# Two gather-attention units of a hybrid decoder step placed one slot earlier in the schedule

## The diff under test

Sample units 1 (G = 0, e = 0) and 4 (G = 1, e = 0) have all their parts one slot earlier. Nothing else is touched: the instructions, their shapes and the buffers are the same, only their order in `plan` differs.

```diff
         sample_units = [(G, e) for G in range(2) for e in (None, 0, 2)]
-        BASE = (0, 3, 6, 9, 12, 15)
+        BASE = (0, 2, 6, 9, 11, 15)
         SAMPLE_PARTS = {"keys": -1, "scores0": 0, "scores1": 1, "turn": 2, "values": 3, "output": 4}
```

## The computation

```python
m, st = _mixer_sample(_rms(hs, norm_mix_pre[l]), lp, cache_cmp_kv[l], cache_slc_kv[l], page_table,
                      cache_win_kv[l], state_rg_h[l], state_rg_conv[l])
# inside, for each branch (selected: gk, gv are the chosen 64-row blocks; window: the last 512 rows)
s = jnp.einsum('bthgd,bhtkld->bthgkl', q_r, gk) * scale
p = _masked_softmax(s.reshape(bsz, t, N_KV, GROUP, k_sel * SLC_BLOCK), ms).reshape(s.shape)
o_slc = jnp.einsum('bthgkl,bhtkld->bthgd', p.astype(gv.dtype), gv)
s = jnp.einsum('bthgd,bshd->bthgs', q_r, kw) * scale
p = _masked_softmax(s, mw)
o_win = jnp.einsum('bthgs,bshd->bthgd', p.astype(vw.dtype), vw)
return gates[..., 0:1] * o_cmp + gates[..., 1:2] * o_slc + gates[..., 2:3] * o_win
```

## The kernel as it stood

| | |
|---|---|
| time, median of 3 runs | 2140.31 us (2139.47 to 2140.62) |
| the profiled execution's own time | 2140.62 us |
| its span in the trace | 2138.8 us |
| TensorE (PE) busy | 2041.5 us (95%) |
| VectorE (DVE) busy | 954.6 us (45%) |
| ScalarE (ACT) busy | 461.2 us (22%) |
| GpSimd (POOL) busy | 504.9 us (24%) |
| share of PE in the chain that ended last | 86%, of DVE 8% |
| granted TensorE clock, mean | 0.973 |
| attention of layer 0, of layer 1 | from about 328 to 510 us, from about 1375 to 1555 us |

### One profiled run, no edit

One profiled execution on the slowest core, in us unless ns is written; L12 is line 12 of the kernel. 1 busy time (PEld: TensorE's weight loads), 2 busy tenths in 40 slices (PEclk: granted clock), 3 DMA queues, 4 the chain that ended last, 5 costly groups with the idle time before them and its releaser, 6 DMA issues.

```text
span 2138.8 us, 30665 instructions
## 1 busy us (share of the span) xinstructions
PE 2041.5 (95%) x11930; PEld 1657.8 (78%) x11930; DVE 954.6 (45%) x1945; ACT 461.2 (22%) x1034; POOL 504.9 (24%) x646
## 2 busy tenths in 40 slices
PE   7999997888999999999999999888899999999997
PEld 6789885556888888888887988755588888888885
DVE  4464336672453154154346623377615521522524
ACT  3340013332211011012225211133322111100111
POOL 2000213433212032033300022154411321311312
PEclk9999997999999999999999999989999999999998
DMA  9404432440322232233621062514312322222211
GB/s 278 102 1 149 158 129 92 165 144 7 91 79 79 72 86 79 69 89 99 167 77 32 11 217 92 195 52 187 89 40 62 97 75 79 83 70 79 87 31 48
DMA packets 246639, 205.24 MB, mean 96 GB/s; under 512 B 26808, under 2 KB 232352, under 8 KB 244064
## 3 DMA queue, kind: packets, MB, share of 16 engines
q1 hardware_dynamic: 231680, 126.13, 20.6%
q0 software_dynamic: 14816, 77.15, 9.9%
HBM read 197.09 MB, written 14.48 MB: 99 GB/s over the span
## 4 chain that ended last, share of the span: by engine, by line
PE 86%; DVE 8%; ACT 2%; issue 2%; SPq 1%; POOL 0%; DMA 0%; DVEq 0%; ACTq 0%
PE ps L388 47%; PE ps L880 24%; PE ps L508 6%; PE ps L509 6%; PE ps L569 2%; PE ps L557 1%; DVE ov L1840 1%; DVE ps L2013 1%; DVE ar L2067 1%; PE ps L597 0%; ACT ov L1500 0%; DVE ov L1852 0%; DVE ts L1692 0%; SPq L994 0%; ACT hT L1500 0%
## 5 line engine op out<-in xcount | busy, mean ns | idle before, releaser
L388 PE MATMUL ps<-ov,wr 128*128 128x272 f32 x1024 | 240.8, 393 | 0.0
L880 PE MATMUL ps<-ar,w 128*128 128x272 f32 x960 | 226.5, 393 | 0.0
L388 PEld LDWEIGHTS ps<-ov,wr 128*128 128x128 f32 x1024 | 194.1, 190 | 39.3
L388 PE MATMUL ps<-hT,wr 128*128 128x272 f32 x896 | 212.7, 395 | 0.6 <-ACT ov L1432 0.6
L880 PEld LDWEIGHTS ps<-ar,w 128*128 128x128 f32 x960 | 182.6, 190 | 37.4
L388 PEld LDWEIGHTS ps<-hT,wr 128*128 128x128 f32 x896 | 171.2, 191 | 36.8 <-issue 1.4
L388 PE MATMUL ps<-ov,ar 128*128 128x272 f32 x768 | 180.1, 393 | 2.0 <-DVE hT L2055 2.0
L388 PEld LDWEIGHTS ps<-ov,ar 128*128 128x128 f32 x768 | 145.7, 190 | 32.0 <-issue 2.4
L508 PE MATMUL ps<-ar,w 128*128 128x256 f32 (+1 forms) x576 | 166.1, 370 | 0.0
L509 PE MATMUL ps<-ar,w 128*128 128x256 f32 (+1 forms) x576 | 164.7, 368 | 0.0
L388 PE MATMUL ps<-hT,ar 128*128 128x272 f32 x640 | 151.5, 393 | 0.8 <-ACT ov L1432 0.6
(11 more groups left out here) (359 smaller groups left out, 3064.9 us busy)
## 6 DMA issues: line engine op xcount, KB each, us to landing
wr<-in_ffn_w_in SPq DMA_DIRECT2D x53, 512.0 KB, 3.7
ar<-in_ffn_w_in SPq DMA_DIRECT2D x43, 512.0 KB, 3.7
wr<-in_ffn_w_down SPq DMA_DIRECT2D x27, 512.0 KB, 4.0
ar<-in_ffn_w_down SPq DMA_DIRECT2D x21, 512.0 KB, 4.1
ar<-in_cache_win_kv POOLq DMA_DIRECT2D x4, 2048.0 KB, 8.2
out_s_win<-in_cache_win_kv SPq DMA_DIRECT2D x16, 508.0 KB, 8.0
wr<-in_w_in SPq DMA_DIRECT2D x14, 512.0 KB, 3.5
ar<-in_w_in SPq DMA_DIRECT2D x12, 512.0 KB, 3.5
```

The costliest lines, as they stand in the source:

```text
L388: mm = lambda o, a, b, st, sp: nc.tensor.matmul(o, a, b, start=st, stop=sp)
L880: j = nc.tensor.matmul(pst[:, b + i, 0:TH], w[:, k, :], rhs(k), start=first and k == 0, stop=k == 3, skip_group_check=True)
```

## A guess before measuring

No engine is full; PE walks a fixed order and idles waiting for DVE. Terms +3.3, +3 and -3 us make +3.3 us a layer, +6.6 for both, 2147 us; less one, 2146 us, between 2134 and 2156.

## Measured

New time over old: 1.0297, so slower.

The changed kernel took 2203.05 us (median; 2201.88 to 2205.96), against 2140.07 us for the kernel before, a ratio of 1.0297 with a 95% interval of 1.0282 to 1.0311. It is 63 us slower.

What follows compares the result with a forecast made beforehand.

Steps and rivals of the forecast that it cites:

- only idle time and clock can change: In the attention: no instruction is added or taken away, so only idle time and the clock can change.
- the early keys push VectorE's next maxima back: Slots 2 and 11: key transposes ahead of the row maxima make DVE slip by about 4.1 us and 4.7 us.
- 4.1, 1 and 3 us: Losses a layer: 4.1 us slip behind unit 1's keys, 1 us longer lower clock, 3 us for unit 4's keys.
- the lower clock behind it: Slot 2, unit 1: longer idle keeps PE at 1.2 GHz longer, 1 us; no such term for unit 4.
- the scores' new place: Units 1 and 4 on PE: the prediction gave no cost term for their scores standing earlier.
- the unit's turn with more PE work behind its scores gives back 1.5 us: Unit 1's own turn, with more PE work behind its scores, gives back about 1.5 us.
- its value product fills PE's idle in slot 14, 3 us: Mostly slot 14: unit 4's value product, about 3.7 us, lies ready where PE idled 4.2 us; estimated -3 us.
- The sum: Both units' losses and gains over the attention: +3.3 us a layer, +6.6 us for both layers, 2147 us.
- the 3.3 that were carried on: Unit 1's net loss as the prediction stated it: +3.3 us a layer.
- unit 4's keys act as unit 1's do: Slot 11: unit 4's keys likewise go ahead of the maxima; DVE slips 4.7 us, PE's wait for keys goes, +3 us.
- its loss is made good: Unit 4: +3 us for its early keys stands against -3 us for its value product filling PE's idle.
- the two credits: Gains counted: about 1.5 us from unit 1's turn and 3 us from unit 4's value product, mostly in slot 14.

## Review

### Why the prediction was wrong

The main cause of the 63 us: each of the two units that were moved forward makes PE wait long at two places in each layer (5.1 and 3.2 us for unit 1, 5.5 and 2.6 us for unit 4), and close behind each wait stands a long group of small-tile scores, which then runs wholly or in part at 1.2 GHz while VectorE waits for what comes behind it. In layer 0 PE idles 12.9 us more (25.1 to 38.0) and is busy 18.6 us longer on the same matmuls, because 92.0 us of the attention ran at the lower clock and not 44.5 us. With only the keys and the first half of the scores early the kernel took 2173.65 us (+32), with only the second half, turn and values early 2174.96 us (+33). A slot is one step of the schedule, here from the first row maximum of a prompt unit on VectorE to that of the next.

Point by point:

- **That only idle time and clock can change.** Right: 30665 instructions in both, and DVE, ACT and POOL busy as long as before.
- **That the early keys push VectorE's next maxima back, by 4.1 us in slot 2 and 4.7 us in slot 11.** Right. Slots 0 and 1 together grew by 4.4 us (19.6 to 24.0) and slot 10 by 5.0 us (5.5 to 10.5). PE's wait ahead of unit 0's turn went from 0.72 to 5.12 us, and over the end of slot 10 PE's wait ahead of the end of unit 3's turn went from 0.51 to 5.46 us. With nothing but the keys early the kernel took 2158.4 us, +17.7 us or 8.9 us a layer. The prediction's own terms for this were 4.1, 1 and 3 us, 8.1 together.
- **That the lower clock behind it is worth 1 us a layer for unit 1, and nothing for unit 4.** This is one step that failed. With the keys alone early it held: PE was busy 1.9 us longer over both layers. What stands behind the idle once the whole unit moves was not looked at: the first half of the unit's scores, 32 matmuls of 32x512 that take 3.6 us at full clock. In slot 2 and in slot 11 they took about 7 us, at a granted clock of 0.50. In slot 2 the clock was low ahead of the wait in both kernels (0.50 from 345 us on); before, it was back from 362.7 us, ahead of the scores, and now from 374.7 us, behind them. In slot 11 it fell with the wait. With the two idles filled by matmuls whose products nobody reads, the scores took 3.6 us in both places and the kernel 2184.98 us, 18 us less although PE does more. The Trainium skill, "TensorE: Matmul & The Clock Gate", in the section "HAM oscillation — how this bites in real kernels", tells of PE's waits, there for DMA, that put the clock down again and again, so that each following group starts cold, and prices the loss at the throttled time times (1 - 1.2/2.4). By that page 47.5 us more at the lower level would be an estimate of 23.7 us a layer; the trace has 18.6 us, since PE was idle for part of that time. So the trace agrees in kind.
- **That the scores' new place costs nothing of itself.** It was not in the sum at all. Early keys with the first half of the scores early as well cost 31.6 us and not 17.7. The added 14 us are the lower clock: PE was busy 16.1 us longer than with the keys alone early (2059.5 us against 2043.4), and idle no longer. On PE the scores now stand ahead of the next prompt scores, so VectorE, with 2.22 us of work in the 9 us from 365.1, waits for them. Putting the keys alone back in the changed kernel gave 2205.9 us, no gain, since PE then waited for them ahead of these same scores: slot 2 took 20.7 us.
- **That the unit's turn with more PE work behind its scores gives back 1.5 us, and its value product fills PE's idle in slot 14, 3 us.** The step that turned a loss into a near draw, and its sign was wrong: slots 4 to 8 grew by 5.6 us and slots 13 to 16 by 3.4 us. Unit 1's turn still waited, one slot earlier (idle of slot 5 before 2.26 us, of slot 4 now 2.56 us), and so did unit 4's (slot 14 before 2.44 us, slot 13 now 1.90 us). In slot 14 a new wait took the place of the old, 2.62 us for unit 5's keys. The credit was also too large for what there was: of the 4.2 us of idle between 430 and 457 us, 1.72 us were PE's wait for unit 4's own keys, whose end was in the sum already. PE's timeline of the kernel before:

```profile
435.03 0.58 PE L388 MATMUL ps<-ar,w 32*32 32x512 f32 x1 [1.72 <-DVE wr L2067]
```

  The value product did fill time on PE, but VectorE, in list order, waited for it (1.81 us in slot 5, 3.25 us in slot 14) ahead of the next unit's keys, 4.66 us, and these ahead of the next maxima. VectorE's timeline of the changed kernel in slot 14, then PE's:

```profile
487.20 0.34 DVE L2126 SCALAR_TENSOR_TENSOR hT<-ps,sm,hT 64x128 f32<-64x128 f32 x1 [3.25 <-PE ps L388]
487.57 4.66 DVE L2067 STREAM_TRANSPOSE ar<-ar 128x2048 f32<-128x2048 f32 x2
...
492.38 4.87 PE L388 MATMUL ps<-ar,w 32*32 32x512 f32 x32 [2.62 <-DVE ar L2067]
```

  In slot 6 PE then idled 3.17 us for PSUM banks that ACT was still to read, where that product had covered the wait before, and again a group of scores ran slow behind it. With only these keys put ahead of the value parts the changed kernel took 2180.27 us, 23 us less.
- **The sum.** For unit 1 the terms 4.1, 1 and -1.5 us make 3.6 us, not the 3.3 that were carried on; over both layers that is 0.6 us and explains nothing of the miss.
- **That unit 4's keys act as unit 1's do, but that its loss is made good, so that unit 1 carries 3.3 us a layer and unit 4 nothing.** The first is right, the second failed with the credits: unit 1 alone early took 2174.3 us, +33.6 us, half of the loss, and unit 4 carries the other half.

So the direction and the first wait were right, and the size was off by ten times, 6 us against 63: the two credits should have been losses, and the clock a main term. What the turns in slots 4 and 13 cost by themselves stays open, as no run moved them alone.

### What to carry to other kernels

When parts move in one list that all engines follow, follow the moved part on every engine: ask what each engine now does first, and which engine waits behind it. A value product that fills PE's idle is no gain if VectorE must pick it up before it prepares PE's next work. Price an idle of PE by what stands right behind it: here 5 us of idle ahead of 3.6 us of scores made them 7. And a product that looks movable may be what hides another wait, as for PSUM banks.

### What was not expected of the hardware

The clock stayed at 1.2 GHz for 11 us although PE was full: of the time from 363.8 to 374.7 us, 7.05 us were the scores, matmuls on 32x32 tiles, four at a time. In slot 11 it stayed down over about 7 us of them and 3.1 us of other matmuls behind them. With the keys alone early, the same idle was followed by the turn and the prompt's larger matmuls, and the clock came back much sooner (PE full from 363.99 us, 0.50 up to 367.85 us, 1.00 from 368.80 us). The group of scores behind 128x512 fillers ran at 2.4 GHz from its first matmul to its last (granted clock 1.00, 3.6 us). Why it stayed down over the scores stays open: no run changed the size of their tiles alone. And more work was faster: nine matmul calls more a layer took 18 us off the time.
